# A decoder layer on eight cores: two token groups take one pass over the up and down weights, and attention runs one group ahead

## The chip, the cores and the metric

The kernel runs on the 8 cores of one Trainium2 chip, the same program on each core with its own share of the tokens; the cores exchange nothing. The metric is the device time of the slowest core in microseconds (us), as the median over runs. A core has five engines that take their instructions in order and wait for one another on semaphores: TensorE (PE), VectorE (DVE), ScalarE (ACT), GpSimd (POOL) and SyncE (SP). SP and POOL also issue most of the DMA transfers.

## What is computed

One layer of a decoder over 16384 prompt tokens and 1024 sample tokens, model width 1024. The reference, cut to what matters here:

```
h = rmsnorm(x, g_pre_mix)
q, k, v, u = split(h @ w_in)                       # 512 | 128 | 128 | 512 columns
attn   = window attention (128 back, 8 query heads, 2 kv heads, sinks) of rope(q), rope(k), v
pooled = (trailing mean of u over 2/4/8/16 positions - u) @ pool_w * pool_scale
mix = concat(rmsnorm(attn), rmsnorm(pooled)) @ w_out
x = x + rmsnorm(mix, g_post_mix)
hf = rmsnorm(x, g_pre_mlp)
ff = square(relu(hf @ w_up)) @ w_down              # d_ff = 4096
x = x + rmsnorm(ff, g_post_mlp)
x = x + sigmoid(x @ w_ple_gate + b) * (p @ w_ple)
```

It also returns the last keys, values and pooling inputs.

## The kernel before

**Tiles.** A core has 17 tiles of 128 tokens and one halo tile, in 6 groups (`GT`, line 22): group 0 has two real tiles (256 columns), groups 1 to 5 have three (384). Channels lie on partitions, tokens on the free axis, so each weight block of 128x128 is the stationary operand of one matmul and the group's tokens stream past it. Every norm sums squares over channels: ACT squares eight chunks, POOL adds them up, one matmul with ones sums over partitions into PSUM bank 7, ACT makes the reciprocal root (Ln, then Exp).

**Pieces.** The work of a group is a list of pieces (kind, group, number). The first part: `xs xm xr h` (input norm, into the bf16 buffer `rot`), `q k u v` with `qr kr ue` (projections, rotary), `pool pmm pe` (pooling), `qk ex mk pv pd pl pn` (scores, exponentials, masks, weighted sums), `ps pa cmA car ct` and `cmP cpr` (the two norms into `catT`), `out oe` (8 pieces of 8 matmuls against `w_out`, copies and squares), `m2 mr m3 m4 m5 hr m6`: `m2` is the norm's matmul, `m3` scales on DVE (line 1158) and adds the residual on POOL (line 1266), `m4` squares on ACT and adds on POOL (line 515, `accP`), `m5` is the next norm's matmul, and `m6` writes `hf` into `rot` on DVE (line 1164). The second part: `up` (32 pieces of 8 matmuls, line 719), `re` (relu on ACT, square on DVE into `h1T`), `down` (32 pieces of 8, line 734), `fe` (copy and square on ACT, add on POOL into `accB`), `dm fr` (norm), `x3` (DVE line 1183, then the residual on POOL line 1270), `xb` (bf16 copy on ACT into `rot`), `gate` (8 pieces of 8 matmuls and 2 more against `w_ple`), `tn` (tanh on ACT, DVE, POOL line 1276, store of the result).

**Order.** `order()` (line 117) gives each piece a key from the tables `PACE0`, `PACE`, `TIME` and sorts; the keys do nothing else. Every engine walks the same list `ORDER` and runs its share of each piece, so an engine never passes a piece that waits. `first_part` of groups 0, 1 and 2 and the second part of group 0 are interleaved by hand at the start. Then, for g = 1, 2, 3, the second part of g runs with the first part of group g+2 among its down pieces: `out` of g+2 stands between `dm` and the first `gate` of g, `m2` to `m6` of g+2 lie among the up pieces of g+1. Groups 4 and 5 end the program without a first part beside them; `gate` of 4 is kept for the very end.

**Weights.** A block is 1 MB in bf16 (128x4096): 8 of `up`, 8 of `down`, 2 each of `out` and `gate`. In HBM they are fp32. At first use (group 0) POOL issues a DMA that casts a block into a ring slot (`cast`), and SP stores it to scratch (`scr_*`); four blocks go straight from memory to memory (`cm`). Later groups fetch from scratch on SP (`fetch`). The ring has three slots, and two more (`ring_ff` over the buffer `ff`, `ring_x2` over an input buffer) at the start. A slot is refilled when its last block has been used (`slot_free`).

**What the steps of the prediction touch.** `up` waits for the whole `m6` of its group (semaphore `s_hf`); `down` piece by piece for `h1T`; `gate` for `xb`; `x3` for `fr`. MLP pieces share three PSUM banks in turn (`mlp_bank`). SP also issues the copies of the old keys and values at key `old`, among the last group's down pieces.

Of the kernel before, what the change touches and what calls it, by code (L numbers as in the profile page):

```python
# [1504 lines left out]
```

## Time and profile before

| | |
|---|---|
| median of the runs | 965.23 us (lowest 963.47) |
| span of the profiled execution, slowest core | 954.2 us (cores 943.6 to 954.2) |
| PE busy | 810.5 us, 85% |
| DVE, ACT, POOL busy | 495.0, 404.0, 410.6 us |
| PE lines 734 (down) and 719 (up), busy | 248.7 and 235.7 us |
| DMA | 176.79 MB, mean 185 GB/s |

The profile is of one execution, which has a span (first to last instruction on the slowest core); its own device time is not given apart, and the runs' times are 9 to 11 us above its span. The page cuts the span into 40 slices of 23.9 us with one digit per engine. Where an engine is idle, a row of the timeline ends with the idle time and the one who ended it, in brackets. A matmul's row ends later than the next one starts, since matmuls overlap; the distance between starts is what a piece costs.

### The profile page before, as it was taken

What the parts mean: (1) busy time and instruction counts of PE and PEld (TensorE: products, weight loads), DVE (VectorE), ACT (ScalarE), POOL (GpSimd) and SP (SyncE); (2) the same over time, 40 slices, a digit from 0 to 9 for tenths busy, and PEclk for the clock granted to TensorE, in tenths of its full rate; (3) what the DMA queues carried; (4) which work ended last, traced back from release to release, by engine and by line L of the source; (5) the groups of instructions that cost most, each with busy time, mean ns of one, the idle gap of its engine ahead of it and who ended that gap; (6) DMA issues with size and microseconds to landing.
All of it is one profiled execution on the core that took longest, in us unless ns stands there. A gap on an engine that the chain in (4) does not pass through costs nothing.

```text
span 954.2 us, 17287 instructions; the slowest of 8 cores (943.6 to 954.2 us)
## 1 busy us (share of the span) xinstructions
PE 810.5 (85%) x5134; PEld 469.7 (49%) x5134; DVE 495.0 (52%) x883; ACT 404.0 (42%) x846; POOL 410.6 (43%) x464
## 2 busy tenths in 40 slices
PE   0746777968777899989999989999989999999965
PEld 0424434643554656445656445656445666656533
DVE  2767974788144454463756463756463540250062
ACT  3244454436235440645640645640645531341132
POOL 3145643465266320637630637630637421220165
PEclk9957869997998999999999999999999999999988
DMA  8999968998984672336742336752434766666852
GB/s 216 173 208 165 136 176 245 178 222 223 249 247 141 243 240 97 131 132 245 247 175 97 129 136 244 246 173 96 140 134 179 245 204 197 205 199 207 195 199 101
DMA packets 28185, 176.79 MB, mean 185 GB/s; under 512 B 4512, under 2 KB 5792, under 8 KB 9760
## 3 DMA queue, kind: packets, MB, share of 16 engines
q1 hardware_dynamic: 20368, 138.84, 43.4%
q0 software_dynamic: 7296, 35.98, 21.1%
q10 hardware_dynamic: 432, 0.86, 0.4%
q8 instruction: 46, 0.75, 0.3%
q14 instruction: 43, 0.35, 0.1%
HBM read 176.00 MB, written 32.90 MB: 219 GB/s over the span
## 4 chain that ended last, share of the span: by engine, by line
PE 55%; DVE 13%; DMA 11%; issue 9%; POOL 7%; ACT 4%; DVEq 0%; ACTq 0%; POOLq 0%; SPq 0%
PE ps L734 22%; PE ps L719 17%; PE ps L552 4%; DMA xbuf<-xin 3%; DMA ring<-scr_up 3%; PE ps L745 2%; DMA ring<-w_down 2%; PE ps L525 2%; PE ps L560 2%; POOL accX L515 2%; DMA ring<-scr_gate 2%; POOL accP L515 2%; PE ps L699 1%; DVE mixb L1158 1%; DMA ring<-w_up 1%
## 5 line engine op out<-in xcount | busy, mean ns | idle before, releaser
L734 PE MATMUL ps<-h1T,ring 128*128 128x384 bf16 (+1 forms) x1536 | 248.7, 318 | 8.1 <-DMA ring<-w_down 6.0
L719 PE MATMUL ps<-rot,ring 128*128 128x384 bf16 (+1 forms) x1440 | 235.7, 322 | 12.5 <-DMA ring<-scr_up 4.6
L734 PEld LDWEIGHTS ps<-h1T,ring 128*128 128x128 bf16 x1536 | 148.7, 98 | 100.6 <-issue 16.9
L719 PEld LDWEIGHTS ps<-rot,ring 128*128 128x128 bf16 x1440 | 140.1, 98 | 106.2 <-issue 23.6
L1178 DVE TENSOR_TENSOR h1T<-hr 128x384 bf16<-128x384 bf16 (+1 forms) x192 | 103.3, 546 | 134.9 <-ACT hr L913 134.4
L515 POOL TENSOR_TENSOR accB<-accB,sq 128x384 f32<-128x384 f32 (+1 forms) x42 | 43.0, 1023 | 275.9 <-ACT sq L773 275.3
L913 ACT ACTIVATE hr<-ps 128x384 bf16<-128x384 f32 (+1 forms) x192 | 88.3, 468 | 100.5 <-PE ps L719 92.9
L515 POOL TENSOR_TENSOR accP<-accP,sq 128x384 f32<-128x384 f32 (+1 forms) x102 | 104.2, 1022 | 32.5 <-ACT sq L773 28.2
L699 PE MATMUL ps<-catT,ring 128*128 128x384 bf16 (+1 forms) x352 | 63.7, 328 | 16.1 <-DVE catT L1152 8.9
L745 PE MATMUL ps<-rot,ring 128*128 128x384 bf16 (+1 forms) x384 | 68.7, 321 | 4.1 <-DMA ring<-scr_gate 2.4
L1266 POOL TENSOR_TENSOR xbuf<-xbuf,mixb 128x384 f32<-128x384 f32 (+1 forms) x48 | 49.2, 1029 | 43.9 <-DVE mixb L1158 43.9
L1158 DVE SCALAR_TENSOR_TENSOR mixb<-mixb,gcol,RX 128x384 f32<-128x384 f32 (+1 forms) x48 | 42.6, 906 | 36.8 <-ACT RX L765 36.8
L552 PE MATMUL ps<-rot,wi 128*128 128x384 bf16 (+1 forms) x288 | 54.5, 342 | 7.9 <-DVE rot L1041 5.3
L773 ACT ACTIVATE sq<-xbuf 128x384 f32<-128x384 f32 (+1 forms) x84 | 41.7, 509 | 41.7 <-POOL xbuf L1266 24.6
L1189 DVE SCALAR_TENSOR_TENSOR th<-th,ps 128x384 f32<-128x384 f32 (+1 forms) x48 | 25.4, 530 | 63.6 <-ACT th L945 63.6
L699 PEld LDWEIGHTS ps<-catT,ring 128*128 128x128 bf16 x352 | 34.5, 101 | 43.3 <-issue 26.7
L1270 POOL TENSOR_TENSOR ff<-ff,xbuf 128x384 f32<-128x384 f32 (+1 forms) x40 | 42.7, 1083 | 30.0 <-DVE ff L1183 30.0
L773 ACT ACTIVATE sq<-ps 128x384 f32<-128x384 f32 (+1 forms) x102 | 48.4, 475 | 13.6 <-PE ps L677 11.4
L745 PEld LDWEIGHTS ps<-rot,ring 128*128 128x128 bf16 x384 | 37.5, 99 | 31.0 <-issue 10.6
L515 POOL TENSOR_TENSOR accX<-accX,sq 128x384 f32<-128x384 f32 x35 | 35.6, 1017 | 35.5 <-ACT sq L773 30.3
L1276 POOL TENSOR_TENSOR ff<-ff,th 128x384 f32<-128x384 f32 (+1 forms) x40 | 38.3, 960 | 28.2 <-DVE th L1189 27.9
L823 ACT ACTIVATE ubuf<-ps 128x384 f32<-128x384 f32 (+1 forms) x24 | 11.3, 472 | 88.3 <-PE ps L560 83.2
(150 smaller groups left out, 1002.6 us busy)
## 6 DMA issues: line engine op xcount, KB each, us to landing
ring<-scr_dn SPq DMA_DIRECT2D x42, 1024.0 KB, 5.5
ring<-scr_up SPq DMA_DIRECT2D x40, 1024.0 KB, 6.7
ring<-scr_gate SPq DMA_DIRECT2D x12, 1024.0 KB, 5.0
ring<-scr_out SPq DMA_DIRECT2D x9, 1024.0 KB, 5.9
xbuf<-xin SPq DMA_DIRECT2D x5, 1536.0 KB, 8.5
ring<-w_down POOLq DMA_DIRECT2D x6, 1024.0 KB, 14.1
scr_dn<-ring SPq DMA_DIRECT2D x6, 1024.0 KB, 8.0
y<-ff POOLq DMA_DIRECT2D x16, 384.0 KB, 5.0
```

The lines of the kernel that those rows point to most:

```text
L515: e.tensor_tensor(out=a[:, 0:n], in0=a[:, 0:n], in1=sq_of(ev)[:, 0:n], op=ALU.add).then_inc(s_acc.sem, 1)
L552: last = e.matmul(ps[:, pair + ab, 0:N - lo], lhsT=wi[:, a + ab, k, :], rhs=rot_of(g, N)[:, k, lo:N], start=(k == 0), stop=(k == 7))
L699: last = e.matmul(ps[:, 3 + i % 4, 0:M], lhsT=buf[:, (i % 4) * 1024 + k * 128:(i % 4) * 1024 + k * 128 + 128], rhs=v8(catT, M)[:, k, :], s ...
L719: last = e.matmul(ps[:, mlp_bank((kind, g, i)), 0:M], lhsT=buf[:, k * 512 + (i % 4) * 128:k * 512 + (i % 4) * 128 + 128], rhs=rot_of(g, M) ...
L734: last = e.matmul(ps[:, bank, 0:M], lhsT=buf[:, k * 128:(k + 1) * 128], rhs=h1T[:, k, 0:M], start=(k == 0), stop=(k == 31))
L745: last = e.matmul(ps[:, mlp_bank(("gate", g, i)), 0:M], lhsT=buf[:, (i % 4) * 1024 + k * 128:(i % 4) * 1024 + k * 128 + 128], rhs=rot_of(g ...
L773: e.activation(out=sq_of(ev)[:, 0:n], in_=src, func=AF.Square).then_inc(s_sq.sem, 1)
L913: e.activation(out=hr[n % 3][:, 0:M], in_=ps[:, mlp_bank(("up", g, i)), 0:M], func=AF.Relu).then_inc(s_relu.sem, 1)
L1158: e.scalar_tensor_tensor(out=v, in0=v, scalar=gcol[:, 24 + i:25 + i], in1=RX[:, 0:M], op0=ALU.mult, op1=ALU.mult).then_inc(s_mx.sem, 1)
L1178: e.tensor_tensor(out=h1T[:, i, 0:M], in0=h, in1=h, op=ALU.mult).then_inc(s_h1.sem, 1)
L1266: e.tensor_tensor(out=v, in0=v, in1=v8(mixb, M)[:, i, :], op=ALU.add).then_inc(s_x2.sem, 1)
L1270: e.tensor_tensor(out=v, in0=v, in1=x_real(g)[:, i, :], op=ALU.add).then_inc(s_x3.sem, 1)
```

## The change

- Groups 0 and 1 run their second parts together (`merged_part`): an up block, once in its slot, serves the pieces of both. `d_ff` is taken in two halves: up pieces 0 to 15, down against the first half of the channels (16 pieces a group), up 16 to 31, down against the second half. The results of the first half are copied out (`fa`, ACT), the second half is added from PSUM on DVE (`fe`), so the 16 copies of the two groups become 16 copies on ACT and 16 adds on DVE. Group 0 takes its up pieces 0 to 11 ahead of group 1's.
- A down block is now 8 of 128x128 columns for half of `d_ff` and two output chunks at first use; scratch keeps the old layout. Group 1 fetches no up or down block of its own: 104 blocks pass the ring where there were 120.
- The first part of groups 3, 4 and 5 runs in the second part of groups 2, 3 and 4, one group ahead. Its keys (`a`, `f`) now differ per group. The input of group 2 is loaded later (at `m2` of group 1), the first `load_pe` too.
- `gate` of group 4 stays at the end; three of its pieces now stand ahead of `dm` of group 5. The copies at key `old` keep their key, while the keys of group 5 move.

The diff, cut to its core:

```diff
+MERGED = (0, 1)
+def merged_part():
+    for m in range(32):
+        for g in MERGED:
+            if m < 16:
+                ahead = g == 0 and m < 12
+                u = T["mu0"] + T["mus0"] * m if ahead else T["mu1"] + T["mus1"] * m + 0.4 * g
+            else:
+                u = T["mu2"] + T["mus2"] * (m - 16) + 0.45 * T["mus2"] * g
+            o += [(u, ("up", g, m)), (u + 1.7, ("re", g, m))]
+    for h in range(2):
+        for c in range(8):
+            for g in MERGED:
...
+                o += [(d, ("down", g, 16 * h + 2 * c)), (d + 0.25 * T["mds"], ("down", g, 16 * h + 2 * c + 1)),
+                      (d + 0.5 * T["mds"] + 0.4, ("fa" if h == 0 else "fe", g, c))]
...
-    "a1": 70.0, "f1": 1.02, "a2": 140.0, "f2": 1.0, "a": 32.5, "f": 1.09, "cm": 46.5, "esk": 27.5, "pwp": 33.0,
+    "a1": 70.0, "f1": 0.9, "a2": 168.0, "f2": 1.22, "a": (29.0, -4.0, -10.0), "f": (0.69, 0.88, 0.92), "cm": 46.5, "esk": 27.5, "pwp": 33.0,
...
-    o += second_part(0, T["up0"], T["us0"], T["dn0"], T["ds0"], T["x30"], T["gt0"], T["gs0"])
-    for g in range(1, 4):
-        s = T["s1"] + T["period"] * (g - 1)
-        o += second_part(g, s, T["us"], s + T["dn"], T["ds"], s + T["x3"], s + T["gt"], T["gs"])
-        o += first_part(g + 2, s + T["a"], T["f"], PACE, T["p"])
+    o += merged_part()
+    for n, g in enumerate(range(2, 5)):
+        s = T["s1"] + T["period"] * n
+        gt, gs = (s + T["gt"], T["gs"]) if g < 4 else (s + T["gt4"], T["gs4"])
+        o += second_part(g, s, T["us"], s + T["dn"], T["ds"], s + T["x3"], gt, gs)
+        o += first_part(g + 1, s + T["a"][n], T["f"][n], PACE, T["p"])
...
+    def block_of(k, g, i):
+        return k, (0 if g in MERGED and k in ("up", "down") else g), i // 4
...
+    EARLY = {("out", 0, 0): 0, ("out", 0, 1): 4, ("up", 0, 0): 3, ("up", 0, 1): 2, ("up", 0, 2): 1, ("out", 1, 0): 0,
+             ("out", 1, 1): 4}
...
+    def down_at(g, i):
+        if g in MERGED:
+            return i // 2, 8 * (i % 2), 16 * (i // 16), 16
+        return 8 + i // 4, 8 * (i % 4), 0, 32
...
+                elif kind == "fa":
+                    e.wait_ge(s_dn.sem, s_dn.at[g, i])
...
+                    e.activation(out=ff_sum(g, i), in_=ps[:, mlp_bank(("down", g, i)), 0:M],
+                                 func=AF.Copy).then_inc(s_ffa.sem, 1)
...
+                elif kind == "fe" and g in MERGED:
+                    e.wait_ge(s_dn.sem, s_dn.at[g, 8 + i])
+                    e.wait_ge(s_ffa.sem, s_ffa.at[g, i])
+                    e.tensor_tensor(out=ff_sum(g, i), in0=ps[:, mlp_bank(("down", g, 8 + i)), 0:M], in1=ff_sum(g, i),
+                                    op=ALU.add).then_inc(s_ffm.sem, 1)
...
-                if (kind, g, i) == ("up", 0, 5):
-                    block_done(e, place.index(4))
+                if (kind, g) == ("m2", 1):
+                    block_done(e, blocks.index(("out", 1, 1)))
                     load_x(2)
```

How the instructions move, at the three places of which the prediction speaks.

**The turn from one group's down to its gate.** On PE before, at the end of group 1 (`h1T`, then the norms' matmuls on `asum` and `accB`, the `out` pieces of group 3 on `catT`, the first `gate` piece on `rot`):

```order
L734 MATMUL ps<-h1T,ring_106 128x384 x8
L734 MATMUL ps<-h1T,ring_107 128x384 x32
L525 MATMUL ps<-asum,ones_f 128x384
L525 MATMUL ps<-accB,ones_f 128x384
L699 MATMUL ps<-catT,ring_108 128x384 x32
L699 MATMUL ps<-catT,ring_106 128x384 x24
L745 MATMUL ps<-rot_48,ring_107 128x384 x8
```

On PE now, at the end of group 2 (line 821 is down, 611 the norms' matmul, 832 and 842 the gate piece):

```order
L821 MATMUL ps<-h1T,ring_112 128x384 x16
L821 MATMUL ps<-h1T,ring_113 128x384 x32
L611 MATMUL ps<-accP,ones_f 128x384
L611 MATMUL ps<-accB,ones_f 128x384
L832 MATMUL ps<-rot_48,ring_111 128x384 x8
L842 MATMUL ps<-peT,wp 128x384 x2
```

The `out` pieces have gone ahead into the down pieces, and `m5` of group 3 (on `accP`) has come from the up pieces to this place. On POOL now, the same turn (the end of `m4` of group 3 on `accP`, the last add of group 2's `fe` into `accB`, `x3` of group 2 on `ff`, and the input squares of group 4 into `accX`):

```order
L601 TENSOR_TENSOR accP<-accP,sq_87 128x384
L601 TENSOR_TENSOR accP<-accP,sq_88 128x384
L601 TENSOR_TENSOR accB<-accB,sq_89 128x384
L1376 TENSOR_TENSOR ff<-ff,xbuf_45 128x384 x5
L601 TENSOR_TENSOR accX<-accX,sq_87 128x384
L1376 TENSOR_TENSOR ff<-ff,xbuf_45 128x384
L601 TENSOR_TENSOR accX<-accX,sq_88 128x384
```

Before, POOL's adds into `accB` were followed there by six of the eight `x3` adds at once, and `m3` and `m4` came later, among the up pieces.

**The turn from group 4 to group 5.** On DVE before (`m6` of group 5 on `rot_48` among the relu squares of the up pieces; `x3` of group 4 on `ff` begins eight rows after it):

```order
L1178 TENSOR_TENSOR h1T<-hr_100 128x384
L1164 SCALAR_TENSOR_TENSOR rot_48<-xbuf_45,gcol,RA 128x384 x8
L1178 TENSOR_TENSOR h1T<-hr_101 128x384
L1178 TENSOR_TENSOR h1T<-hr_102 128x384
L1178 TENSOR_TENSOR h1T<-hr_100 128x384
```

On DVE now (line 1255 is `m3` of group 5, 1292 `x3` of group 4, 1261 `m6` of group 5, 1279 the relu square of group 5's first up pieces):

```order
L1249 SCALAR_TENSOR_TENSOR catT<-catT,gcol,RA 128x384 x4
L1255 SCALAR_TENSOR_TENSOR mixb<-mixb,gcol,RX 128x384 x8
L1292 SCALAR_TENSOR_TENSOR ff<-ff,gcol,RF 128x384 x8
L1261 SCALAR_TENSOR_TENSOR rot_48<-xbuf_45,gcol,RA 128x384 x8
L1279 TENSOR_TENSOR h1T<-hr_106 128x384
```

`m6` of group 5 now stands behind the whole `x3` of group 4, and the first up piece of group 5 waits for it.

**The start.** On PE before, behind the `out` pieces of group 1 (`catT`) come up pieces of group 0 (`rot_46`, 256 columns) and projections of group 2 (`rot_48`, `wi`):

```order
L699 MATMUL ps<-catT,ring_ff 128x384 x8
L719 MATMUL ps<-rot_46,ring_108 128x256 x16
L552 MATMUL ps<-rot_48,wi 128x384 x16
L719 MATMUL ps<-rot_46,ring_108 128x256 x8
L525 MATMUL ps<-accP,ones_f 128x384
L719 MATMUL ps<-rot_46,ring_108 128x256 x8
L552 MATMUL ps<-rot_48,wi 128x384 x16
L719 MATMUL ps<-rot_46,ring_106 128x256 x24
```

On PE now, behind the same `out` pieces:

```order
L785 MATMUL ps<-catT,ring_x_115 128x384 x8
L805 MATMUL ps<-rot_46,ring_112 128x256 x16
L611 MATMUL ps<-accP,ones_f 128x384 x2
L805 MATMUL ps<-rot_47,ring_ff 128x384 x16
L611 MATMUL ps<-accX,ones_f 128x384
L805 MATMUL ps<-rot_47,ring_ff 128x384 x16
```

The two norms `m2` and `m5` of group 1 follow each other with nothing between, and then group 1's own up pieces (`rot_47`).

## Rows read from the trace of the kernel before

**Rows 1.** The page, 40 slices of the span: PE and DMA in tenths, GB/s

```profile
PE   0746777968777899989999989999989999999965
DMA  8999968998984672336742336752434766666852
GB/s 216 173 208 165 136 176 245 178 222 223 249 247 141 243 240 97 131 132 245 247 175 97 129 136 244 246 173 96 140 134 179 245 204 197 205 199 207 195 199 101
```

**Rows 2.** Windows: length, then busy PE, PEld, DVE, ACT, POOL, clock, DMA share, GB/s

```profile
292.70:352.60 59.90, 54.67 (x342) 33.81 (x341) 30.74 (x62) 30.52 (x65) 24.85 (x31) 0.97 0.60 204
344.80:487.80 143.00, 135.29 (x834) 76.21 (x832) 79.42 (x133) 70.57 (x142) 67.44 (x72) 1.00 0.50 177
487.80:631.00 143.20, 135.37 (x834) 76.20 (x832) 83.40 (x140) 69.50 (x140) 68.03 (x72) 1.00 0.49 171
631.00:774.10 143.10, 137.79 (x855) 78.15 (x853) 79.13 (x144) 66.24 (x133) 60.29 (x65) 1.00 0.49 162
```

**Rows 3.** Timeline of PE, turn of group 1: start, us, instructions, idle before

```profile
409.45 0.60 PE L661 MATMUL ps<-PT,vE 128*64 128x512 bf16 x4
...
410.73 6.66 PE L734 MATMUL ps<-h1T,ring 128*128 128x384 bf16 x40
417.62 0.88 PE L525 MATMUL ps<-asum,ones_f 128*128 128x384 f32 x2 [0.22 <-DVE asum L1141]
419.75 0.88 PE L525 MATMUL ps<-accB,ones_f 128*128 128x384 f32 x2 [1.25 <-POOL accB L515]
...
423.37 4.29 PE L699 MATMUL ps<-catT,ring 128*128 128x384 bf16 x25 [1.28 <-DVE catT L1152]
...
433.81 1.63 PE L745 MATMUL ps<-rot,ring 128*128 128x384 bf16 x8
```

**Rows 4.** Timeline of POOL, same turn: the first x3 add

```profile
422.84 1.24 POOL L1270 TENSOR_TENSOR ff<-ff,xbuf 128x384 f32<-128x384 f32 x1 [3.35 <-DVE ff L1183]
```

**Rows 5.** Timeline, m2 to m5 of group 2: PE, first and last POOL instruction

```profile
273.42 0.81 PE L525 MATMUL ps<-accP,ones_f 128*128 128x384 f32 x2
...
276.39 1.31 POOL L1266 TENSOR_TENSOR xbuf<-xbuf,mixb 128x384 f32<-128x384 f32 x1 [5.68 <-DVE mixb L1158]
...
291.75 1.19 PE L525 MATMUL ps<-accB,ones_f 128*128 128x256 f32 x2 [7.18 <-POOL accB L515]
...
298.45 1.11 POOL L515 TENSOR_TENSOR accP<-accP,sq 128x384 f32<-128x384 f32 x1
```

**Rows 6.** Windows behind that idle time of PE

```profile
291.70:295.70 4.00, 3.95 (x12) 2.09 (x13) 0.88 (x2) 1.35 (x4) 2.64 (x4) 0.50 0.02 4
295.70:299.70 4.00, 4.00 (x24) 2.33 (x23) 2.75 (x4) 2.75 (x7) 3.44 (x4) 0.91 0.00 0
```

**Rows 7.** Groups by form: count, busy us, mean ns of one, idle before

```profile
L1270 POOL TENSOR_TENSOR ff<-ff,xbuf 128x384 f32<-128x384 f32 x32 | 36.5, 1158 | 26.5 <-DVE ff L1183 26.5
L1183 DVE SCALAR_TENSOR_TENSOR ff<-ff,gcol,RF 128x384 f32<-128x384 f32 x32 | 33.7, 1095 | 1.1 <-ACT RF L765 1.1
L1164 DVE SCALAR_TENSOR_TENSOR rot<-xbuf,gcol,RA 128x384 bf16<-128x384 f32 x40 | 25.6, 692 | 1.1 <-ACT RA L765 1.1
```

**Rows 8.** DMA of 0 to 350 us: a queue's packets, MB, share; a block's landing time

```profile
q1 hardware_dynamic: 6721, 42.34, 35.1%
...
ring<-w_down POOLq DMA_DIRECT2D x6, 1024.0 KB, 14.1
```

**Rows 9.** Timeline of PE, start

```profile
140.63 3.71 PE L719 MATMUL ps<-rot,ring_ff 128*128 128x256 bf16 x32
...
146.53 0.88 PE L525 MATMUL ps<-asum,ones_f 128*128 128x384 f32 x2 [0.35 <-DVE asum L1141]
```

**Rows 10.** Timeline of SP near the end, and PE's wait

```profile
889.70 0.63 SPq L1329 DMA_DIRECT2D kold_s<-sk_raw  x1
...
894.52 25.56 SPq L1297 DMA_DIRECT2D ring<-scr_gate  x4
...
910.94 2.72 PE L745 MATMUL ps<-rot,ring 128*128 128x384 bf16 x8 [2.38 <-DMA ring<-scr_gate]
```

More of the change, by code:

```diff
@@ L201, in build_nc, with first_use, in_memory, written @@
     conv = [(k, b) for k, n in (("out", 2), ("up", 8), ("down", 8), ("gate", 2)) for b in range(n)]
-    def cast_src(k, b):
-        return full[k][b].rearrange("p (c n) -> p c n", c=2)
+    def first_use(k, b, of):
+        if k == "down":
+            h, c = b // 4, 2 * (b % 4)
+            return of[k][c:c + 2, :, 2048 * h:2048 * h + 2048].rearrange("c p n -> p c n")
+        return of[k][b].rearrange("p (c n) -> p c n", c=2)
+    def in_memory(k, b, of):
+        if k == "down":
+            h, c = b // 4, 2 * (b % 4)
+            return of[k][c:c + 2, :, 2048 * h:2048 * h + 2048].rearrange("c p (q n) -> (c p) q n", q=2)
+        return of[k][b].rearrange("p (c n) -> (p c) n", c=4)
+    def written(k, g, b):
+        if k == "down" and g not in MERGED:
+            return [d_cv[k, b // 2], d_cv[k, 4 + b // 2]]
+        return [d_cv[k, b]]
     def is_cast(ev):
@@ L420, in build_nc @@
     s_h1 = signal("h1", pieces("re"))
-    s_dn = signal("dn", pieces("fe"))
-    s_ffc = signal("ffc", pieces("fe"))
+    s_dn = signal("dn", [(g, c if k == "fa" else 8 + c) for k, g, c in ORDER if k in ("fa", "fe")])
+    s_ffa = signal("ffa", pieces("fa"))
+    s_ffm = signal("ffm", [ev for ev in pieces("fe") if ev[0] in MERGED])
+    s_ffc = signal("ffc", [ev for ev in pieces("fe") if ev[0] not in MERGED])
     s_dm = signal("dm", [g for g, _ in pieces("dm")])
@@ L470, in mlp_free @@
             return s_relu, s_relu.at[g, i]
+        if k == "down" and i < 8:
+            return s_ffa, s_ffa.at[g, i]
+        if k == "down" and g in MERGED:
+            return s_ffm, s_ffm.at[g, i - 8]
         if k == "down":
-            return s_sq, s_sq.at["fe", g, i]
+            return s_sq, s_sq.at["fe", g, i - 8]
         if k == "gate":
@@ L512, in add_sq @@
         if ev[2]:
-            a = acc_of(ev[0])
+            a = acc_of(ev[0], ev[1])
             e.wait_ge(s_sq.sem, s_sq.at[ev])
@@ L723, in _ @@
                 elif kind == "down":
-                    c, part = divmod(i, 4)
-                    bank = mlp_bank((kind, g, c))
-                    if part == 0:
-                        ring_wait(("down", g, c))
-                        free, value = mlp_free((kind, g, c))
-                        e.wait_ge(free.sem, value)
-                    buf = ring[place[blocks.index(("down", g, c))]]
-                    for k in range(8 * part, 8 * part + 8):
-                        if c == 0:
-                            e.wait_ge(s_h1.sem, s_h1.at[g, k])
-                        last = e.matmul(ps[:, bank, 0:M], lhsT=buf[:, k * 128:(k + 1) * 128],
-                                        rhs=h1T[:, k, 0:M], start=(k == 0), stop=(k == 31))
-                    if part == 3:
+                    d, k0, kb, nk = down_at(g, i)
+                    bank = mlp_bank((kind, g, d))
+                    if k0 == 0:
+                        ring_wait(block_of("down", g, i))
+                        free, value = mlp_free((kind, g, d))
+                        e.wait_ge(free.sem, value)
+                    buf = ring[place[blocks.index(block_of("down", g, i))]]
+                    col = 128 * nk * (d % 2) if g in MERGED else 0
+                    for k in range(k0, k0 + 8):
+                        if d % 8 == 0:
+                            e.wait_ge(s_h1.sem, s_h1.at[g, kb + k])
+                        last = e.matmul(ps[:, bank, 0:M], lhsT=buf[:, col + k * 128:col + (k + 1) * 128],
+                                        rhs=h1_of(g, kb + k), start=(k == 0), stop=(k == nk - 1))
+                    if k0 + 8 == nk:
                         last.then_inc(s_dn.sem, 1)
@@ L920, in _ @@
                         e.wait_ge(s_dm.sem, s_dm.at[g - 1])
-                    elif i == 0 and g:
+                    elif i == 0:
                         e.wait_ge(d_y.sem, d_y.at[g - 1, 6])
                         e.wait_ge(s_dm.sem, s_dm.at[g - 1])
-                    elif i == 0:
-                        block_done(e, max(j for j in range(len(blocks)) if place[j] == 3))
                     e.activation(out=v8(ff_of(g), M)[:, i, :], in_=ps[:, bank, 0:M], func=AF.Copy).then_inc(s_ffc.sem, 1)
@@ L1220, in _ @@
                 if is_cast(blocks[j]) and before[j] >= 0:
-                    k, g, b = blocks[before[j]]
-                    casts.setdefault(seq[seq.index((k, g, 4 * b + 3)) + 2], []).append(j)
+                    casts.setdefault(seq[seq.index(last_of(before[j])) + 2], []).append(j)
             for kind, g, i in ORDER:
@@ L1295, in fetch @@
                 slot_free(e, j)
-                e.wait_ge(d_cv[k, b].sem, 16)
-                e.dma_start(out=ring[place[j]][:], in_=scr[k][b, :, :]).then_inc(d_ring[place[j]].sem, 16)
+                for cv in written(k, g, b):
+                    e.wait_ge(cv.sem, 16)
+                if (k, g) == ("down", 0):
+                    src, dst = first_use(k, b, scr), ring[place[j]][:].rearrange("p (c n) -> p c n", c=2)
+                else:
+                    src, dst = scr[k][b, :, :], ring[place[j]][:]
+                e.dma_start(out=dst, in_=src).then_inc(d_ring[place[j]].sem, 16)
             load_x0(e, 0)
@@ L1334, in _ @@
                         e.wait_ge(d_cast[place[j]].sem, d_cast[place[j]].at[j])
-                        e.dma_start(out=scr[kind][i // 4, :, :], in_=ring[place[j]][:]).then_inc(d_cv[kind, i // 4].sem, 16)
+                        e.dma_start(out=first_use(kind, i // 4, scr),
+                                    in_=ring[place[j]][:].rearrange("p (c n) -> p c n", c=2)).then_inc(d_cv[kind, i // 4].sem, 16)
                     while nblk < len(blocks) and before[nblk] < j:
```

105 lines of the change are left out of this document (73 added, 32 removed), and 13 rows, old and new, of tables (PACE, TIME).

## Prediction

> **What bounds the kernel now.** I read the page's slices first: PE stands at 8 or 9 of 10 from the fourteenth slice to the third from last, while in the first thirteen it is mostly at 6 to 8 beside DMA at 8 or 9 [rows 1]. The windows then show three like periods of 143 us with PE busy 135.3, 135.4 and 137.8, so PE is the bound and only 7.7, 7.8 and 5.3 us are open, 20.8 together [rows 2]. The timeline shows where: between the last down piece of a group (ends 417.4) and its first gate piece (starts 433.8, done 435.4) lie 18 us, of which the 64 out matmuls of another group fill 10.4 [rows 3]. That turn is a chain through ACT, POOL, PE, ACT, DVE, POOL, ACT; POOL's first x3 add comes 5.4 us after the last down piece [rows 4]. It cannot be shortened, only filled. So the question is what fills each turn afterwards.
>
> Yardsticks: a piece of 8 matmuls with 384 columns costs 1.30 us (five in 6.66 with the overlap of the last), one with 256 columns 0.87 (four in 3.71, likewise) [rows 3, 9]. Up or down of a full group is 41.6, a gate piece with its 2 extra matmuls 1.63, a whole gate 13.0; a first part is 135.4 - 96.2 = 39.2.
>
> The sum is made on the profiled execution, span 954.2; the median of the runs, 965.2, is 11.0 more, and I add the difference to it.
>
> **1. The merged pass itself.** No matmul goes or comes: every weight block is still loaded into the array once per group. What goes is 16 fetches of 1 MB. Where they ran, in group 1's up, DMA was busy 0.60 [rows 2], so they were nearly hidden. The 16 ACT copies of fe stay and 16 DVE adds come, in a stretch where both engines are half idle: nothing.
>
> **2. The start, until group 2's up begins.** At 352.6 the kernel before has done the first parts of 0, 1, 2, the MLP of 0 and up of 1. Afterwards the same point also holds down of 1 (41.6) but not gate of 0 (8 x 1.1 = 8.8): it breaks even at 385.4.
> Until the norm at 146.5 [rows 9] the two orders are alike. Then come 8 out pieces (10.4) and 8 up pieces of group 0 (7.0) with small waits: 168. Now m2 and m5 of group 1 follow with no work between. In the trace, POOL's first add starts 3.0 us after m2, and the last ends 23.2 us later, after 22 adds, 1.05 each [rows 5]; 15 of these belong to m3 and m4, so m5 comes at 168.5 + 3.0 + 15.8 = 187.3, and m6 needs some 2.3 of norm and 8 x 0.69 [rows 7]: up of group 1 starts at 195, after 27 idle us. Still to do: up 17.4 + 41.6, down 27.8 + 41.6, first part of 2 39.2, together 167.6, so 363 without a wait. Waits: a cast lands after 14.1 us [rows 8]; three slots serve, and four times a block is asked for only 8 to 9 us of PE work (or less) ahead of its use, 4 to 6 us each, 18 in all; clock 2. I take **384, that is -1** against 385.4, between -20 (no waits) and +10.
> By contrast the Trainium skill's page Perfetto Trace Analysis, section Roofline, calls a kernel with low use of both matmuls and HBM bound by latency, not by either; by its 358 GB/s a core, our 136 to 249 GB/s of the first twelve slices [rows 1] are below 70%. By that rule the bytes saved buy nothing here, and the sum would stay at -1; the DMA digits of 8 and 9, which speak for the engines being full, are the rival A below.
>
> **3. Turn of group 2** (t = 0 at the end of its last down piece). Out of group 3 is done ten down pieces earlier. m2 stands after down piece 25, at -7.8. POOL: first add at -4.8, then 8 + 7 adds and one for fe, 16 x 1.03: m5 at +11.7. Only behind it come the last fe add and dm (about +13). Then as in rows 3 and 4, 3.1 us from dm to the first x3 add, but hr goes ahead of fr on ACT: first add at 16. Eight x3 adds at 1.16 [rows 7] with five input squares between them at about 1.02: 30.4; xb and gate piece 0: 31.5. PE has worked 3 of these. Open: **28.5**. Then up of group 3 waits for m6, which DVE interleaves with the input norm of group 4, itself waiting for a norm matmul behind the third gate piece: about 52 against 41 when PE is there; I take **8**.
>
> **4. Turn of group 3.** m2 stands 15 pieces before the end (-19.5); first add -16.5, 17 adds: m5 at about +1, wanted at -3.9: 4.9 open. Then the chain of rows 3 and 4, with all seven input squares of group 5 on POOL among or ahead of the x3 adds: 5.3 + 7.1 + 9.3 = 21.7, gate piece at 23; PE works 3.1 of it. **24.8** in all.
>
> **5. Turn of group 4.** m5 of group 5 as above: 4.7 open. dm at 2.35, x3 on DVE from 4.7, 8 x 1.10, then m6 8 x 0.69 [rows 7]: up of group 5 at 19. **23** in all. Before, m6 was done long ahead among the up pieces.
> Three turns: 28.5 + 8 + 24.8 + 23 = 84.3, less 20.8 open before: **+63**. Lower bound: only the x3 chain is open, 14 a turn (18 less norm and gate piece), +21.
>
> **6. Attention of 3, 4, 5 packed closer.** From the last weighted sum to the next norm takes 8.2 us, to the refilled catT 5.8 more [rows 3]; between stood five down pieces, now three (group 2) or four, then one or two. Short by 8 and twice 5, 18; the small waits of before are in the 20.8 already. I take **+12**, between 0 and 20.
>
> **7. Clock.** After 7.2 idle us [rows 5] the granted clock was 0.50 for 4 us, the lower of its two levels (1.2 GHz), and 0.91 over the next 4 [rows 6]: 2.3 us lost a pause. About six longer pauses, some with PE waiting anyway: **+8**, 0 to 14.
>
> **8. The end.** The copies of old keys were issued after the seventh down fetch of group 5; now after the fourth. The next fetch landed 21 us after the copies' issue [rows 10]; three blocks in the ring last 15.6, so PE waits about 5.5 in down of 5. Gained: the gate's wait (2.4) there before. **+3**, 0 to +6.
>
> Sum: -1 + 63 + 12 + 8 + 3 = **+85**: span 1039, time **1050**.
>
> **Rivals.** *A, it pays at the start:* 42.34 MB took 35.1% of 350 us [rows 8], 2.9 us/MB; 16 MB are 46 us, if DMA is what PE waits for. PE's own work allows at most 363, -22. With turns as before: 943, faster. For it: DMA 8 and 9. Against: the open turns. It wins only if the three turns cost less than 43 instead of 84. *B, turns open only by the x3 chain:* POOL through m3 and m4 in time, start -10, +21, tail +3: 979. For it: POOL is idle half of each period [rows 2]. Against: in the trace PE waited 7.2 us for just this queue of POOL's (accB behind m3 and m4) [rows 5]. *C, both cancel:* start -20, +21: 966. *D, casts in the merged pass come late at every block:* 12 blocks x 5 more: 1110.
>
> **Chances.** Forecast 0.70, 1000 to 1078; A 0.03; B 0.14, 968 to 1000, of which 0.06 below 984.5; C 0.06; D 0.07. A measurement here tells about 2% from no change. Faster by over 2%: 0.03 (A). Within: C, part of B: 0.12. Slower: 0.85. The range runs from 980, into B, to 1078; below it lie A, C and part of B, above it D, 0.2 together. The forecast's own range is 1000 to 1078.
>
> **What would show it.** PE idle 25 to 30 us before group 1's first up piece; up of group 2 starting near 384; after the last down piece of groups 2 and 3 some 30 and 20 us without MLP work, ended by POOL; 18 us before group 5's up, ended by DVE's m6; a DMA wait inside down of 5. It would be wrong if up of 2 starts before 365 or the three turns together stay under 45 us.

## The result, and the profile after

The changed kernel takes **1108.65 us** (four runs, 1107.0 to 1111.32) where the kernel before takes 967.27, the median of four runs on the same chip. One of those four was slow (1063.13), and the ratio leaves such runs out: 1.151 times as long, 95% interval 1.145 to 1.157. Measured once more on another chip it was 1.155 times (1.153 to 1.157), and that narrower figure is the yardstick for the experiments; there, 0.01 of the ratio is 9.6 us. The forecast was 1050, range 980 to 1078: the direction was right, and over two fifths of the loss were missing. The profiled span is 1105.4 against 954.2: 151.2 more, where the sum had 85.

The page after: busy times, then the slices that answer to [rows 1] (27.6 us each now), with the granted clock.

```profile
PE 838.1 (76%) x5134; PEld 480.6 (43%) x5134; DVE 481.9 (44%) x899; ACT 417.4 (38%) x850; POOL 413.7 (37%) x464
PE   1648590889988978998935898893598996499865
PEclk9859685899998988999967899997899998699897
DMA  8999961198589549533414423352154353157631
```

The same 5134 matmuls are there. DMA is seldom full: from the seventh slice on it stands at 8 or 9 in five slices only, and from the seventeenth on nowhere above 7. PE falls to 0 in the seventh slice and to 3 and 5, 3 and 5, 6 and 4 in three pairs of slices further on, and in each of them the clock falls with it. The timeline of PE (start, us, instructions, idle time before and who ended it) gives the places, from the norms of group 1 to the first up piece of group 5:

```profile
186.00 1.62 PE L611 MATMUL ps<-accP,ones_f 128*128 128x384 f32 x2 [19.25 <-POOL accP L601]
198.14 4.92 PE L805 MATMUL ps<-rot,ring_ff 128*128 128x384 bf16 x16 [10.52 <-DVE rot L1261]
...
384.34 4.06 PE L805 MATMUL ps<-rot,ring 128*128 128x384 bf16 x24
...
549.34 0.81 PE L611 MATMUL ps<-accP,ones_f 128*128 128x384 f32 x2
549.98 7.96 PE L821 MATMUL ps<-h1T,ring 128*128 128x384 bf16 x48
570.72 1.62 PE L611 MATMUL ps<-accP,ones_f 128*128 128x384 f32 x2 [12.77 <-POOL accP L601]
573.22 1.62 PE L611 MATMUL ps<-accB,ones_f 128*128 128x384 f32 x2 [0.88 <-ACT RA L849]
579.32 0.48 PE L832 MATMUL ps<-rot,ring 128*128 128x384 bf16 x1 [4.49 <-ACT rot L1032]
...
591.66 0.48 PE L832 MATMUL ps<-rot,ring 128*128 128x384 bf16 x1 [1.43 <-ACT rot L1032]
...
613.35 2.72 PE L805 MATMUL ps<-rot,ring 128*128 128x384 bf16 x8 [8.35 <-DVE rot L1261]
...
754.48 1.62 PE L611 MATMUL ps<-accP,ones_f 128*128 128x384 f32 x2 [7.01 <-POOL accP L601]
...
763.82 0.88 PE L611 MATMUL ps<-accB,ones_f 128*128 128x384 f32 x2 [2.36 <-POOL accB L601]
780.00 1.62 PE L611 MATMUL ps<-accX,ones_f 128*128 128x384 f32 x2 [15.30 <-POOL accX L601]
...
928.58 1.62 PE L611 MATMUL ps<-accP,ones_f 128*128 128x384 f32 x2 [7.00 <-POOL accP L601]
...
956.36 43.69 PE L805 MATMUL ps<-rot,ring 128*128 128x384 bf16 x256 [16.16 <-DVE rot L1261]
...
1027.74 23.04 PE L821 MATMUL ps<-h1T,ring 128*128 128x384 bf16 x128 [6.89 <-DMA ring<-scr_dn]
```

Up of group 2 begins at 384.34, where the forecast had 384. Ahead of group 1's up PE idles 19.25 + 10.52. Turn 2 (of group 2) begins at 557.9: `m2` of group 3 stood only 7.96 us of down pieces ahead, and `m5`, which needs POOL's additions behind `m2`, can start only 21.4 us after it, so PE waits 12.77 at `m5`, 0.88 at `dm`, then 13.5 over the eight matmuls of the first gate piece, each of which waits for its bf16 copy (the first and the last are shown), and 8.35 for `m6`. Turns 3 and 4 have the same shape (7.01, 2.36, 15.30 and 7.00, 2.36, 16.16): the turn of [rows 3], which `out` pieces filled before, now stands open, as the prediction said. Down of 5 waits 6.89 for a block behind the copies of the old keys.

Where the time lies, by windows: length, then busy PE, PEld, DVE, ACT, POOL, clock, DMA share and GB/s. First the kernel before: all behind the start, then up of group 2, the MLP of groups 4 and 5 near the end, and the end.

```profile
352.50:954.20 601.70, 561.98 (x3427) 319.31 (x3425) 283.05 (x481) 253.45 (x513) 247.98 (x264) 0.99 0.53 174
433.80:495.40 61.60, 58.88 (x352) 34.23 (x350) 35.57 (x55) 36.33 (x74) 39.60 (x42) 1.00 0.64 224
782.00:910.00 128.00, 123.97 (x751) 73.18 (x749) 22.95 (x45) 34.61 (x76) 22.41 (x23) 0.99 0.68 201
910.00:954.20 44.20, 29.36 (x160) 15.48 (x160) 20.04 (x24) 14.10 (x25) 29.05 (x32) 0.89 0.36 135
```

Then the changed kernel: all from up of group 2 on, then up 2, down 2, turn 2, up 3, down 3, turn 3, up 4, down 4, turn 4, down 5, the end.

```profile
384.30:1105.40 721.10, 562.27 (x3254) 312.47 (x3251) 279.40 (x503) 268.69 (x529) 269.85 (x287) 0.90 0.41 141
384.30:474.40 90.10, 74.53 (x438) 43.96 (x436) 41.84 (x84) 39.16 (x80) 42.60 (x51) 0.92 0.64 206
474.40:557.90 83.50, 76.36 (x476) 42.04 (x473) 35.53 (x64) 35.41 (x70) 27.69 (x32) 0.98 0.37 132
557.90:613.30 55.40, 18.05 (x67) 7.56 (x66) 24.24 (x31) 21.77 (x38) 37.70 (x37) 0.65 0.21 81
613.30:688.40 75.10, 70.73 (x432) 38.44 (x432) 36.16 (x85) 30.45 (x59) 15.29 (x19) 0.94 0.37 126
688.40:761.50 73.10, 60.87 (x338) 34.08 (x336) 18.86 (x28) 24.90 (x52) 29.39 (x28) 0.93 0.40 144
761.50:797.90 36.40, 13.88 (x65) 6.73 (x66) 22.77 (x29) 14.73 (x29) 23.01 (x23) 0.77 0.20 67
797.90:869.90 72.00, 67.90 (x434) 37.80 (x433) 37.71 (x89) 31.31 (x62) 17.38 (x22) 0.98 0.43 140
869.90:936.70 66.80, 58.82 (x337) 33.46 (x335) 16.52 (x25) 24.01 (x52) 29.41 (x28) 0.95 0.44 158
936.70:956.40 19.70, 1.18 (x4) 0.37 (x4) 14.46 (x16) 6.16 (x12) 11.62 (x10) 0.58 0.23 63
999.90:1050.60 50.70, 43.81 (x257) 25.68 (x256) 0.36 (x1) 6.59 (x15) 5.96 (x6) 0.93 0.68 205
1050.60:1105.40 54.80, 32.64 (x164) 16.68 (x161) 19.85 (x24) 18.98 (x31) 29.81 (x33) 0.83 0.26 96
```

A length less its busy PE is PE's idle time. Behind the start the kernel before idles 39.7 us, the changed one 158.8; and PE is busy 562.3 us there for work that took 562.0 - 32.8 = 529.2 before (down of 1 moved ahead of that point, gate of 0 behind it: 41.6 - 8.8). So of 151.2 us, 119 are idle time behind the start, 33 are the same matmuls taking longer, and the start gives 1 back.

TensorE's granted clock accounts for these 33 us. At its higher level a gate piece of eight matmuls takes 1.46 (first row below, in a stretch at 1.00); at the lower level, 0.50, an up piece of eight takes 2.72 (the row at 613.35 above). So half of the time that PE is busy at 0.50 is lost. The second row is the longest stretch at 0.50 behind the start of the changed kernel, the third the sum of all 17 there (in one of them PE does nothing), the last the sum of the two there in the kernel before (length, then busy times as above):

```profile
595.45 1.46 PE L832 MATMUL ps<-rot,ring 128*128 128x384 bf16 x8
...
560.95:595.09 34.14, 10.01 (x22) 3.33 (x23) 9.32 (x9) 14.77 (x28) 26.44 (x26) 0.50 0.09 33
...
sum 148.54, PE 68.75 PEld 29.96 DVE 51.29 ACT 43.77 POOL 74.27; mean PE 4.04 PEld 1.76 DVE 3.02 ACT 2.57 POOL 4.37
...
sum 12.65, PE 4.45 PEld 1.71 DVE 2.41 ACT 2.03 POOL 3.72; mean PE 2.22 PEld 0.85 DVE 1.21 ACT 1.01 POOL 1.86
```

Half of 68.75 is 34.4, half of 4.45 is 2.2: 32.2 of the 33.1 us.

### The profile page after: what moved, and what is told of

Read it like the earlier page. It is cut to its first block, busy times and chain, and to the rows that moved or that the text cites. A ratio compares the mean times of both kernels' runs of the same rounds, so it can differ in the third digit from the quotient of the medians.

```text
span 1105.4 us, 17380 instructions; the slowest of 8 cores (1083.9 to 1105.4 us)
## 1 busy us (share of the span) xinstructions
PE 838.1 (76%) x5134; PEld 480.6 (43%) x5134; DVE 481.9 (44%) x899; ACT 417.4 (38%) x850; POOL 413.7 (37%) x464
## 4 chain that ended last, share of the span: by engine, by line
PE 53%; DVE 12%; DMA 10%; issue 10%; POOL 8%; ACT 6%; ACTq 0%; DVEq 0%; POOLq 0%; SPq 0%
PE ps L805 18%; PE ps L821 16%; PE ps L785 4%; PE ps L638 3%; POOL accP L601 3%; PE ps L832 3%; PE ps L611 3%; DMA ring<-scr_dn 2%; DMA ring<-w_up 2%; DVE rot L1261 2%; PE ps L646 2%; DVE ff L1292 2%; PE ps L699 1%; POOL accX L601 1%; DVE rot L1138 1%
## 5 line engine op out<-in xcount | busy, mean ns | idle before, releaser
L805 PE MATMUL ps<-rot,ring 128*128 128x384 bf16 (+1 forms) x1472 | 253.8, 329 | 37.1 <-DVE rot L1261 24.5
L805 PEld LDWEIGHTS ps<-rot,ring 128*128 128x128 bf16 x1472 | 146.2, 101 | 134.1 <-issue 54.9
L821 PE MATMUL ps<-h1T,ring 128*128 128x384 bf16 x1024 | 179.6, 333 | 13.8 <-DMA ring<-scr_dn 13.2
L821 PEld LDWEIGHTS ps<-h1T,ring 128*128 128x128 bf16 x1024 | 101.4, 100 | 88.9 <-issue 26.5
L601 POOL TENSOR_TENSOR accB<-accB,sq 128x384 f32<-128x384 f32 x35 | 36.2, 1034 | 198.0 <-ACT sq L860 196.0
L832 PE MATMUL ps<-rot,ring 128*128 128x384 bf16 (+1 forms) x384 | 78.6, 345 | 31.6 <-ACT rot L1032 22.9
L1279 DVE TENSOR_TENSOR h1T<-hr 128x384 bf16<-128x384 bf16 x128 | 51.4, 412 | 96.9 <-ACT hr L1000 96.6
L1255 DVE SCALAR_TENSOR_TENSOR mixb<-mixb,gcol,RX 128x384 f32<-128x384 f32 (+1 forms) x48 | 46.7, 1024 | 80.7 <-ACT RX L852 80.7
L832 PEld LDWEIGHTS ps<-rot,ring 128*128 128x128 bf16 x384 | 39.8, 105 | 68.8 <-issue 51.5
L1359 POOL TENSOR_SCALAR_AFFINE_SELECT PT<-PT 128x512 bf16<-128x512 bf16 x32 | 22.9, 716 | 119.2 <-ACT PT L945 96.7
L1292 DVE SCALAR_TENSOR_TENSOR ff<-ff,gcol,RF 128x384 f32<-128x384 f32 x32 | 34.1, 1118 | 63.0 <-ACT RF L852 63.0
L611 PE MATMUL ps<-accP,ones_f 128*128 128x384 f32 (+1 forms) x36 | 19.5, 631 | 46.9 <-POOL accP L601 46.9
```

Source lines behind the costliest of these rows:

```text
L601: e.tensor_tensor(out=a[:, 0:n], in0=a[:, 0:n], in1=sq_of(ev)[:, 0:n], op=ALU.add).then_inc(s_acc.sem, 1)
L611: e.matmul(ps[:, 7, 0:n], lhsT=ones_f[:], rhs=acc[:, 0:n], start=True, stop=True).then_inc(sig.sem, 1)
L805: last = e.matmul(ps[:, mlp_bank((kind, g, i)), 0:M], lhsT=buf[:, k * 512 + (i % 4) * 128:k * 512 + (i % 4) * 128 + 128], rhs=rot_of(g, M) ...
L821: last = e.matmul(ps[:, bank, 0:M], lhsT=buf[:, col + k * 128:col + (k + 1) * 128], rhs=h1_of(g, kb + k), start=(k == 0), stop=(k == nk - 1))
L832: last = e.matmul(ps[:, mlp_bank(("gate", g, i)), 0:M], lhsT=buf[:, (i % 4) * 1024 + k * 128:(i % 4) * 1024 + k * 128 + 128], rhs=rot_of(g ...
L1255: e.scalar_tensor_tensor(out=v, in0=v, scalar=gcol[:, 24 + i:25 + i], in1=RX[:, 0:M], op0=ALU.mult, op1=ALU.mult).then_inc(s_mx.sem, 1)
```

## The experiments

**Is it the distance or the shared pass?** The kernel before with attention one group ahead and nothing else:

```diff
-        o += first_part(g + 2, s + T["a"], T["f"], PACE, T["p"])
+        if g > 1:
+            o += first_part(g + 1, s + T["a"][g - 2], T["f"][g - 2], PACE, T["p"])
```

(with the changed kernel's `PACE`, `a`, `f`, group 1's gate later, and group 4's and 5's keys and `old` to match).

> The kernel before (groups 0 and 1 apart, 120 blocks) with one part of the change alone: the first parts of groups 3, 4 and 5 run one group ahead, with the changed kernel's keys for them and for groups 2 to 5. The time before was 967, the changed kernel's 1109. Theory, the distance costs nearly everything and the shared pass next to nothing: the same open turns of groups 2, 3 and 4 as in the changed kernel (42, 32 and 26 us of PE idle), without its 13 idle us in up of group 2 that come with two gates there; 1085 to 1105. Rival, the shared pass itself (256-wide pieces, casts, its copies) costs most of the 142 us: 1035 or less.

Measured 1.163 (1.159 to 1.167), 1113 us. The timeline of PE at its turns of groups 2, 3 and 4:

```profile
582.68 1.62 PE L525 MATMUL ps<-accP,ones_f 128*128 128x384 f32 x2 [12.76 <-POOL accP L515]
...
626.45 2.72 PE L719 MATMUL ps<-rot,ring 128*128 128x384 bf16 x8 [8.35 <-DVE rot L1164]
...
766.52 1.62 PE L525 MATMUL ps<-accP,ones_f 128*128 128x384 f32 x2 [6.98 <-POOL accP L515]
...
791.52 1.62 PE L525 MATMUL ps<-accX,ones_f 128*128 128x384 f32 x2 [15.36 <-POOL accX L515]
...
970.33 43.84 PE L719 MATMUL ps<-rot,ring 128*128 128x384 bf16 x256 [16.16 <-DVE rot L1164]
```

The waits of the changed kernel come back to within 0.1 us without any shared pass. It was slower than expected; its trace had one wait that the changed kernel lacks, 10.52 us at group 1's turn for a relu queued on ACT behind the bf16 copies of `x3`. So `x3` of that group was spread (2.2 more units a piece), beside the changed kernel itself:

> The kernel before with the distance of one alone, as in the first experiment, but x3 of group 1 spread over up of group 2: there PE had waited 10.5 us for a relu queued on ACT behind x3's bf16 copies, which the changed kernel does not. Theory: with that wait gone the two halves are clean, and the shared pass is worth nothing either way: the same time as the changed kernel within 7 us, 1.145 to 1.158 times the kernel before. Rival: the shared pass saves its 16 MB or costs its turn at group 1: over 10 us apart, below 1.14 or above 1.16.

> The changed kernel once more, as the yardstick for the three others of this set on the same chip: 1.145 to 1.157 times the kernel before.

Measured 1.158 (1.156 to 1.160) against 1.155 (1.153 to 1.157), though half of that wait stayed (4.96). The distance alone costs what the whole change costs; sharing the pass is worth 3 us in the net, no more than the intervals leave open (the two kernels also differ in that wait and in up of group 2).

**How much is `m5`?** POOL's part between `m2` and `m5` is shortened:

```diff
-                    add_sq(e, (kind, g, i), M)
+                    add_sq(e, (kind, g, i), 16 if kind == "m4" and g > 2 else M)
```

> The changed kernel, but POOL's additions of squares in m4 of groups 3, 4 and 5 cover 16 columns instead of 384 (the norm ahead of the MLP lacks most of its sum), which takes some 7 us out of POOL's chain between m2 and m5, 21 us long. Theory: PE's waits at m5 (12.8, 7.0, 7.0) shrink by 7 each and nothing else takes their place: 15 to 21 us less than the changed kernel, 1.131 to 1.139 times the kernel before if the changed one is at 1.153. Rival: dm and x3 of the group at its turn are late by as much anyway: under 8 us, 1.145 or more.

Measured 1.136 (1.133 to 1.139), 18 us less, as the theory had it. PE's three waits at `m5`:

```profile
570.89 1.62 PE L611 MATMUL ps<-accP,ones_f 128*128 128x384 f32 x2 [7.37 <-POOL accP L601]
...
751.13 0.88 PE L611 MATMUL ps<-accP,ones_f 128*128 128x384 f32 x2 [1.59 <-POOL accP L601]
...
918.23 0.88 PE L611 MATMUL ps<-accP,ones_f 128*128 128x384 f32 x2 [1.59 <-POOL accP L601]
```

They are 5.4 shorter each (7 had been expected), 16.2 together, and the waits behind them (15.2, 8.34, 16.16) are what they were: the parts of a turn add up, none hides another.

**How much is PE's clock?** Matmuls into a free PSUM bank keep PE busy while it waits:

```diff
+            KEEP = {("m5", 1, 0): 100, ("up", 1, 0): 55, ("m5", 3, 0): 68, ("gate", 2, 0): 24, ("up", 3, 0): 44,
+                    ("m5", 4, 0): 36, ("dm", 3, 0): 9, ("xm", 5, 0): 80, ("m5", 5, 0): 36, ("dm", 4, 0): 9, ("up", 5, 0): 86}
+                for _ in range(KEEP.get((kind, g, i), 0)):
+                    e.matmul(ps[:, 3, 0:W], lhsT=wi[:, 1, 0, :], rhs=FILL, start=True, stop=True)
```

> The changed kernel with 547 matmuls more, whose result nobody reads, put where PE waits (ahead of m5 of groups 1, 3, 4, 5, up of 1, 3 and 5, gate of 2, dm of 3 and 4 and the input norm of 5), each lot some 1 us shorter than the wait. Theory, part of the loss is TensorE's clock after pauses (PE is busy 27.6 us longer than before for the same matmuls): the mean granted clock rises from 0.88 towards 0.93 and the time falls by 10 to 22, to 1087 to 1099. Rival, the clock costs no more than the 8 us of the forecast or lies elsewhere: 1101 to 1112.

Measured 1.143 (1.140 to 1.147), inside the theory's range: 11 us less than 1.155 (7 less than 1.151), though more is computed. The windows around turns 2 and 3, of the changed kernel:

```profile
555.00:615.00 60.00, 22.59 (x91) 9.93 (x89) 27.47 (x34) 22.78 (x40) 40.60 (x39) 0.66 0.25 95
750.00:800.00 50.00, 22.96 (x104) 11.42 (x105) 23.32 (x30) 18.80 (x36) 29.29 (x29) 0.76 0.17 60
```

The same two with the matmuls added:

```profile
555.00:615.00 60.00, 44.20 (x237) 23.69 (x235) 25.20 (x35) 23.89 (x43) 36.32 (x36) 0.89 0.22 82
750.00:800.00 50.00, 42.62 (x236) 23.52 (x235) 29.73 (x50) 19.74 (x38) 28.58 (x29) 0.93 0.30 98
```

The mean granted clock rises from 0.66 to 0.89 and from 0.76 to 0.93, over the run from 0.88 to 0.93. The 7 to 11 us are what these matmuls gave back, not the whole cost of the clock. Behind 384.3 us PE is still busy at 0.50 for 51.09 us, none of it with an added matmul; the sum over the 12 stretches there:

```profile
sum 76.42, PE 51.09 PEld 21.20 DVE 20.12 ACT 28.14 POOL 30.39; mean PE 4.26 PEld 1.77 DVE 1.68 ACT 2.35 POOL 2.53
```

Half of the 17.7 us between this and 68.75 is 8.8. So a quarter of the clock's 34 us behind the start came back, and three quarters stayed, much of it behind waits at which no matmul was added.

**The copies of the old keys.** One key, `"old": 790.0` to `842.0`.

> The changed kernel with one key altered: the copies of the old keys and values are issued behind the last weight fetch instead of between the fourth and the fifth down block of group 5. Theory: the 6.9 us that PE waits for a block in down of group 5 vanish, 1100 to 1104. Rival: another wait ends in their place (the gate blocks, or the copies themselves at the end), 1107 to 1111.

Measured 1.148 (1.140 to 1.155): by the time alone undecided. The window from the first down piece of group 5 to the end, which was 105.5 us (50.7 + 54.8 above), decides:

```profile
997.20:1093.10 95.90, 73.85 (x420) 41.43 (x417) 19.56 (x26) 25.57 (x46) 35.73 (x39) 0.90 0.46 163
```

Down of 5 then runs 41.76 us without a wait, and no other wait takes its place: 9.6 us, the 6.89 and 2.6 by which PE is busy longer for the same work (76.45 against 73.85).

**Order within the turn.** `m6` of the next group ahead of `x3`, and 12 up pieces of groups 3 and 4 ahead of the gate:

```diff
+            if k == "m6":
+                t = x3[g - 1] - 1.4 + 0.1 * i
+            elif k in ("up", "re") and i < 12 and g < 5:
+                t = x3[g - 1] + 0.6 * i + (0.7 if k == "re" else 0)
```

> The changed kernel with keys altered at the three turns alone: m6 of the next group stands ahead of x3 on DVE, and the first 12 up pieces of groups 3 and 4 ahead of the gate of the group before (group 5 needs no more, its up follows dm at once). Theory, most of a turn is open only because hf of the next group stands behind x3, norm and gate on DVE and PE: the 16.2 us ahead of up of group 5 go, about 15 of turn 3 and 20 to 25 of turn 2; the 12.8, 7.0 and 7.0 us of waiting at m5 stay; 1050 to 1062. Rival, the chain on POOL sets the pace anyway and gate and x3 only become later: 1085 to 1109.

Measured 1.122 (1.116 to 1.127): 32 us less, between the two. At turn 4 group 5's up now starts at once but then waits 7.99 (core 5) for a relu that ACT has behind bf16 copies, which wait for POOL's `x3`. PE needed the cover, and ACT's order took part of it back.

**Packing attention closer, and the input norms later.**

```diff
-"f": (0.69, 0.88, 0.92)
+"f": (0.60, 0.81, 0.84)
```

> The changed kernel with one row of keys altered: the first parts of groups 3, 4 and 5 are packed into 0.60, 0.81 and 0.84 of their time instead of 0.69, 0.88 and 0.92, so that more down pieces lie behind m2. Theory: PE's waits at m5 (12.8, 7.0 and 7.0 us) fall to 12 together and attention keeps up: 10 to 18 us less than the changed kernel, 1.13 to 1.14 times the kernel before. Rival: attention's own chain through ACT and DVE cannot be packed closer, the waits move to the scores, the sums and the out pieces: within 6 us of the changed kernel.

Measured 1.151 (1.148 to 1.154), 4 us: inside the rival's range. `m2` moves ahead, but `m5` is packed with the rest, and it still starts 21.4 us after `m2`, so PE waits 10.81 at `m5` of group 3 instead of 12.77, and at those of groups 4 and 5 8.30 and 8.29 instead of 7.0: no less together than before, where 12 had been expected.

```diff
-"p": 8.0
+"p": (8.0, 0.0, 0.0)
```

> The changed kernel with the input norms of groups 4 and 5 eight units later in the order, so that their squares on POOL, ACT and their norm matmul stand behind x3 and half of the gate at turns 2 and 3. Theory (the squares among the x3 additions lengthen the turn, as the forecast's steps 3 and 4 had it): the chain to the gate is 5 us shorter at turn 2 and 6 us at turn 3, and m6 of group 3 no longer alternates with h: 10 to 18 us less than the changed kernel, 1.134 to 1.143 times the kernel before. Rival: the later h makes the projections late by as much: 1.147 to 1.157.

Measured 1.150 (1.148 to 1.152), 5 us: inside the rival's range, though part of what the theory said came about. From `m5` of group 3 to up of group 3 it is 37.4 us where it was 42.6, the 5 us expected at turn 2; the 15.3 at the input norm of turn 3 go, but the gate's matmuls wait for their copies in its place.

**All together.** `m6` first, up ahead of gate, `x3` of group 4 spread over up of 5, denser first parts, old keys last:

> The changed kernel with all that the runs showed to be order: m6 ahead of x3 and 12 up pieces ahead of gate, x3 of group 4 spread over up of group 5, the denser first parts, the copies of the old keys last. Theory: the gains add up, 30 + 8 + 12 + 8 us: 1.085 to 1.105 times the kernel before, still slower than it, since m2 to m5 of the next group has no work of its own to hide behind. Rival: each gain only hands the wait on: 1.115 or more.

Measured 1.103 (1.101 to 1.105), at the upper end of the theory's range, 50 us less. Turn 4 is closed but for `m5` (8.28, just ahead) and `dm`:

```profile
913.79 0.88 PE L627 MATMUL ps<-accB,ones_f 128*128 128x384 f32 x2 [2.36 <-POOL accB L617]
914.51 43.44 PE L821 MATMUL ps<-rot,ring 128*128 128x384 bf16 x256
957.79 41.76 PE L837 MATMUL ps<-h1T,ring 128*128 128x384 bf16 x256
```

It is still 10% slower than the kernel before: PE waits 11.47, 8.29 and 8.28 at the three `m5`, and none of the keys tried removed that while attention has only the down pieces of one group to run under.

> The eighth experiment with the first parts at the changed kernel's own pace again (0.69, 0.88, 0.92) and the input norms of groups 4 and 5 later, as in the tenth. Theory: the packing gave nothing and the later norms give 10 us: 1.085 to 1.098 times the kernel before. Rival: with up pieces as cover the squares no longer cost anything: 1.099 to 1.107.

Measured 1.121 (1.119 to 1.124): worse than either expected. With up pieces as cover the later norms make the projections wait, 15.8 us in all for `h` where the experiment above had 5.3; the other 7 of the 17 us, whether packing or the norms, stay open.

**Up of group 2.** Its 15.6 idle us contain one wait of 5.1 for the per-layer inputs of group 0, whose load stands behind eight `x3` additions on POOL.

> The changed kernel with the per-layer inputs of group 0 loaded into another buffer, which is free, so that the load stands ahead of the eight x3 additions of group 0 on POOL instead of behind them (the second halves of group 0's results lie over its present place). Theory: of the 15.6 us that PE idles in up of group 2, the 5.1 us ahead of the first ple matmul are this load alone: 4 to 6 us less than the changed kernel, 1.146 to 1.151 times the kernel before if the changed one is at 1.155, and the trace shows no wait for this load. Rival: the gate blocks, x3 and tanh of two groups in the same stretch hold PE just as long: within 2 us, 1.153 or more.

Measured 1.153 (1.149 to 1.157): undecided. The wait is gone, and up of group 2 takes 85.9 us instead of 90.1, but a weight block (3.25) and the next group's inputs (2.40) now hold PE there.

## Why the prediction was right in kind and short in size

The terms of the sum beside what the trace has (us):

| term, by its step | forecast | measured | from |
|---|---|---|---|
| 1, 2: until up of group 2 | -1 | -1 | 384.3 against 385.4 |
| 3 to 5: the three turns | +84.3 | +85.7 | 12.77 + 0.88 + 13.5 + 8.35; 7.01 + 2.36 + 15.30; 7.00 + 2.36 + 16.16 |
| open before, taken off | -20.8 | -20.9 | 39.7 less 4.0 and 14.8 |
| 6: small waits beside attention | +12 | +21.8 | idle of down 2, up 3, up 4; of down 3 and 4 less `m5` |
| up of group 2 | none | +15.6 | its window |
| tanh waits inside gates 2 and 3 | none | +6.7 | idle of turns 2 and 3 less the waits above |
| 8: down of 5 and the end | +3 | +10.3 | 6.9 + 22.2 less 4.0 + 14.8 |
| 7: PE slower for the same work | +8 | +33.1 | 562.3 against 529.2 |
| sum | +85 | +151 | |

**Right.** The mechanism of the turns and its sizes. The start came out to a microsecond, with 30 idle us ahead of group 1's up (forecast 27). This is a balance, and not a start in which nothing changed: all other idle time of PE there went from 42.6 us (147.0 to 352.5 before: 205.50 less 162.87 busy) to 13.8 (147.0 to 384.3 now: 237.30 less 193.73 and less the 29.8), so the shared pass gained about what its turn at group 1 cost. The three turns cost 85.7 against 84.3. Rival A is out: it needed turns under 43, and in the net the bytes saved bought nothing. By the Trainium skill, page Perfetto Trace Analysis, section Roofline, a kernel that uses neither matmuls nor memory much is bound by dependencies; the experiments agree in the net, since 16 fetches of 1 MB less were worth 3 us. Rivals B and C fall with the turns. Rival D's 1110 meets the measured time by accident: casts late at every block would have moved the start of up 2, which stands at 384.3.

**Wrong: step 7, by its count.** "**Clock.** ... About six longer pauses, some with PE waiting anyway: **+8**, 0 to 14." The term measured 33.1, the largest miss of the sum. The mechanism and the price of a pause were right: behind the start PE is busy at the lower clock in 16 stretches, 68.75 us, so a stretch loses 2.1, where [rows 6] gave 2.3. The number of pauses was wrong. Six of the 16 stretches lie at the three turns and hold 31.7 of the 68.75 us. The other ten follow waits of 2.4 to 6.9 us in up, down, gates and the end (for a weight block, an input, a norm, `pool`, a tanh), which the forecast priced at their idle time alone or not at all. In the kernel before no wait behind the start was longer than 2.4 us, and PE was busy there at the lower clock in one stretch only. That removing such a wait brings back more than the wait is shown once, by the copies of the old keys: 9.6 us for 6.89.

**Wrong: step 6 and two gaps.** Step 6 held the whole open time of before (20.8) to be that of the turns and put 12 for the small waits of now. At the turns before lay 14.3 of it (4.9, 4.8 and 4.6 us idle in 417.5 to 435.5, 560.6 to 578.4 and 703.9 to 721.7, from the last down piece to the end of the first gate piece), so small waits were 6.5; now they are 21.8. Up of group 2 had no term (before, it idles 2.7 us): with the gates of groups 0 and 1 moved into it, gate blocks, `x3` of two groups and the input norm of group 3 meet there, 15.6. And a gate with no up piece between its own pieces waits for tanh, 6.7. Step 8 had the right wait (5.5 forecast, 6.89 measured) and missed the end behind it, which idles 22.2 us where it idled 14.8; with the old keys copied last it still idles 22.1 (95.90 less 73.85), so the pause is not the reason. The trace shows PE waiting 8.8 us there for bf16 copies ahead of a gate's matmuls (five waits), of which the kernel before has none at its end. Each of these is small, and all have the same sign. Our reading, which no run tests, is that each was priced as if the engines around it still had cover, and that the range was too narrow since it let the terms' errors stand apart from one another.

The distance itself follows from the buffers, as we read the kernel: there are three `xbuf` and three `rot`, and while groups 0 and 1 hold two of each through the shared pass, only one later group can be under way. The Trainium skill, page Perfetto Trace Analysis, section Optimization Strategy, says that a gap which repeats for a stretch of the kernel can mean too little room for the next tile; the trace has such gaps, 12.8, 7.0 and 7.0 at `m5` and 13.5 to 16.2 behind it. That room is their reason is not shown: keys alone closed the 16.16 us ahead of group 5's up, and a fourth buffer, which might bring the distance of two back, was not tried.

## What to carry to other kernels

Before saving bytes, ask what the saving takes away as cover, here the `out` pieces that stood in every turn. When work is moved closer to its consumer, write down the chain between them (21.4 us from `m2` to `m5`, most of it POOL's) and count what PE still has to do in between (7.96 us). And when several stalls open at once, add a term for PE's clock, and count the small waits in it too: here it came to 33 us, more than a quarter of the new idle time, and over half of that lay behind waits of 2.4 to 6.9 us outside the turns.
